# Moving the token shuffle's transfers to GpSimd's queue, reordering the sample states' transfers, and placing the norm later in ScalarE's order

### What does this kernel compute?

```python
def mixer(h, ssm0, ssd_buf0, cf_buf0, ...):
    z, xbc, dt, cf_a, cf_g = jnp.split(h @ w_in, [s1, s2, s3, s4], axis=-1)
    xbc, ssd_buf = causal_dwconv(xbc, ssd_buf0, ssd_conv_w, ssd_conv_b)      # width 4
    ...
    y, ssm = ssd_scan(xh, dt, A, B, C, ssm0)        # ssm0: one state of 32 x 64 x 128 per sequence
    y = rmsnorm((y + d_skip[:, None] * xh) * jax.nn.silu(z), ssd_norm_w)
    u = cf_a * jax.nn.sigmoid(cf_g)
    u, cf_buf = causal_dwconv(u, cf_buf0, cf_conv_w, cf_conv_b)              # width 31
    u = jax.nn.silu(layernorm(u, cf_ln_w, cf_ln_b))
    return jnp.concatenate([y, u], axis=-1) @ w_out, ssm, ssd_buf, cf_buf

# x = x + mixer(rmsnorm(x)); x = x + conv_ffn(rmsnorm(x)); rmsnorm(x)
```

### What does the change do?

The writes and reads of the shuffle and the store of the convolution's last rows move from SyncE's program into GpSimd's. GpSimd issues them between its pieces of the scan, in the queue that also loads the weights. SyncE keeps the sample states in stage 2, and issues the load into the buffer that was stored last ahead of its wait for the present sample's update and of that sample's store. In stage 3 the two norm rows of a strip stand behind the second and third eviction of z and no longer behind the first and second. In stage 1 the statistics of the third token tile come before the first projection, and those of the next three move forward among the projections.

```diff
@@ -105,6 +105,7 @@
 NORM_TILES = [("p", a + i * ((n + 1) // 2), (n + 1 - i) // 2) for a, n in PREFIX_TILES for i in range(2)] + [("m", a, 224) for a in range(0, TM, 224)]
 NPN = 6
 NNT = len(NORM_TILES)
+STAT_AT = {(0, 0): 3, (0, 3): 4, (1, 1): 5}
 NPS = 20
 MAIN_AT = (0, 3, 6, 9, 12)
 
@@ -588,11 +589,12 @@
 
         stat(0)
         stat(1)
+        stat(2)
         for t in range(3):
             for i in range(4):
                 prefix_tile(16 + i, t)
-                if t < 2 and i in (0, 1 + t):
-                    stat(2 + 2 * t + min(i, 1))
+                if (t, i) in STAT_AT:
+                    stat(STAT_AT[t, i])
             dt_tile(t)
         for s in range(NK):
             prefix_tile(s, 0)
@@ -977,14 +979,15 @@
         root0(0)
         E.wait_ge(prm_in, 0)
         act.activation(out=A_bc, in_=A_bc, func=AF.Exp).then_inc(*act_wrote.post("A"))
-        square(1)
-        root0(1)
+        for j in range(1, 3):
+            square(j)
+            root0(j)
         for t in range(2):
             for i in range(4):
                 prefix_copy(16 + i, t)
-                if i in (0, 1 + t):
-                    square(2 + 2 * t + min(i, 1))
-                    root0(2 + 2 * t + min(i, 1))
+                if (t, i) in STAT_AT:
+                    square(STAT_AT[t, i])
+                    root0(STAT_AT[t, i])
             dt_out(t)
         for s in range(16, 20):
             prefix_copy(s, 2)
@@ -1145,8 +1148,8 @@
                 act.activation(out=zs[i % 2][:, c0 - W0:c0 - W0 + n], in_=pb[BANK[("z", i, t)]][:, 0:n], func=AF.Silu).then_inc(*act_wrote.post(("z", i, t)))
                 for q in squares[t * len(squares) // 3:(t + 1) * len(squares) // 3]:
                     square_cf(q)
-                if t < 2:
-                    for q in applied[t::2]:
+                if t > 0:
+                    for q in applied[t - 1:t]:
                         norm_cf(q)
             if i > 0:
                 gated(i - 1)
@@ -1269,15 +1272,15 @@
                 x = dve.scalar_tensor_tensor(out=dst[:, k, a:a + n], in0=xst[j % NXS][:, k, 0:n], scalar=pn[:, k, 0:1], in1=rst0[j % 2][:, 0:n], op0=ALU.mult, op1=ALU.mult)
             x.then_inc(*dve_wrote.post(("h", j)))
 
-        normalise(0)
-        normalise(1)
+        for j in range(4):
+            normalise(j)
         E.wait_ge(cm_in, 0)
         dve.tensor_copy(out=cmb[:, 0:512], in_=cm[:, 0:512])
         dve.tensor_copy(out=sel[:, :], in_=sel_f)
         dve.tensor_copy(out=same_b, in_=cm[:, 528:544]).then_inc(*dve_wrote.post("consts"))
         E.wait_ge(act_wrote, "A")
         dve.tensor_scalar(out=A_bc, in0=A_bc, scalar1=-1.0, scalar2=None, op0=ALU.mult).then_inc(*dve_wrote.post("A"))
-        for j in range(2, NPN):
+        for j in range(4, NPN):
             normalise(j)
 
         def dt_tables_p():
@@ -1682,6 +1685,28 @@
                 E.wait_ge(mm_done, ("cc", s - 1, 3))
             pool.dma_start(out=ush[:, :, MU:MS], in_=st_cf[s].rearrange("p (g x) -> p g x", g=8)).then_inc(*hist_in.post(s))
 
+        def u_write(s):
+
+            E.wait_ge(dve_wrote, "uph0")
+            E.wait_ge(dve_wrote, ("u", s, 2))
+            pool.dma_start(out=o_cf[s], in_=stc).then_inc(*stc_out.post(s))
+            if s > 1:
+                E.wait_ge(ush_in, s - 2)
+            pool.dma_start(out=d_u[s % 2].rearrange("(p h) m -> p h m", p=128), in_=uph).then_inc(*uph_out.post(s))
+
+        def u_read(s):
+
+            E.wait_ge(uph_out, s)
+            if s > 0:
+                E.wait_ge(mm_done, ("cc", s - 1, 3))
+            pool.dma_start(out=ush[:, :, 0:MU], in_=d_u[s % 2].rearrange("(g q) m -> q g m", g=8)).then_inc(*ush_in.post(s))
+
+        def v_read(s):
+            E.wait_ge(vph_out, s)
+            if s > 0:
+                E.wait_ge(cf_in, s - 1)
+            pool.dma_start(out=mixcf[:, s, :], in_=d_v[s % 2].rearrange("(p h) m -> p (h m)", p=128)).then_inc(*cf_in.post(s))
+
         band_load(0)
         band_load(1)
         for s in range(NK):
@@ -1690,16 +1715,27 @@
             loads(NPS + 24 + 2 * s + NSLOT)
             for t in range(6):
                 point()
+                if t == 1 and s > 0:
+                    u_read(s - 1)
+                if t == 3 and s > 1:
+                    v_read(s - 2)
             if 0 < s < NK - 1:
                 band_load(s + 1)
-            if s > 0:
+            if s == 0:
+                u_write(0)
+            else:
                 for t in range(4):
                     point()
+                    if t == 0:
+                        u_write(s)
+        hist_load(NK - 1)
         loads(NPS + 24 + 2 * NK + NSLOT)
-        hist_load(NK - 1)
+        u_read(NK - 1)
+        v_read(NK - 2)
         for at in left:
             for p in at:
                 piece(*p)
+        v_read(NK - 1)
         stage_over(E, "pool", 2, END2)
 
         for i in range(NK):
@@ -1801,10 +1837,10 @@
                 sp.dma_start(out=o_pssm[:, g * 512:(g + 1) * 512], in_=hst[:, g, :]).then_inc(*pssm_out.post(g))
             elif what == "sm":
                 n_ = g * NSEQ + c
+                if n_ > 0:
+                    h0_load(n_ - 1 + NH0)
                 E.wait_ge(dve_wrote, ("h1", n_))
                 sp.dma_start(out=o_sssm[c, :, g * 512:(g + 1) * 512], in_=h0f[n_ % NH0]).then_inc(*h0_out[n_ % NH0].post(n_))
-                if n_ > 0:
-                    h0_load(n_ - 1 + NH0)
 
         left = iter(PIECES)
 
@@ -1814,48 +1850,12 @@
                     piece(*p)
                 break
 
-        def u_write(s):
-            E.wait_ge(dve_wrote, "uph0")
-            if s > 1:
-                E.wait_ge(ush_in, s - 2)
-            sp.dma_start(out=d_u[s % 2].rearrange("(p h) m -> p h m", p=128), in_=uph).then_inc(*uph_out.post(s))
-
-        def u_read(s):
-
-            E.wait_ge(uph_out, s)
-            if s > 0:
-                E.wait_ge(mm_done, ("cc", s - 1, 3))
-            sp.dma_start(out=ush[:, :, 0:MU], in_=d_u[s % 2].rearrange("(g q) m -> q g m", g=8)).then_inc(*ush_in.post(s))
-
-        def v_read(s):
-            E.wait_ge(vph_out, s)
-            if s > 0:
-                E.wait_ge(cf_in, s - 1)
-            sp.dma_start(out=mixcf[:, s, :], in_=d_v[s % 2].rearrange("(p h) m -> p (h m)", p=128)).then_inc(*cf_in.post(s))
-
         for s in range(NK):
-            point()
-            point()
-            if s > 0:
-                u_read(s - 1)
-            point()
-            point()
-            if s > 1:
-                v_read(s - 2)
-            point()
-            point()
-            E.wait_ge(dve_wrote, ("u", s, 2))
-            sp.dma_start(out=o_cf[s], in_=stc).then_inc(*stc_out.post(s))
-            u_write(s)
-            if s > 0:
-                for t in range(4):
-                    point()
-        u_read(NK - 1)
-        v_read(NK - 2)
+            for t in range(6 if s == 0 else 10):
+                point()
         for at in left:
             for p in at:
                 piece(*p)
-        v_read(NK - 1)
         sp.dma_start(out=o_cf_old, in_=st_cf_old).then_inc(*old_out.post(0))
         for e in stage_end:
             E.wait_ge(stage_end[e], 3)
```

### What did one profiled run look like?

The page is one execution under the profiler, slowest core; times in us unless marked ns, Lnnn a source line. Parts: engine busy times, 40 slices in busy tenths (PEclk is TensorE's granted clock), DMA queues, the critical chain, the costliest instruction groups (busy, mean ns, idle before and its releaser), DMA issues.

```text
span 2436.1 us, 39932 instructions; the slowest of 8 cores (2420.1 to 2436.1 us)
## 1 busy us (share of the span) xinstructions
PE 2230.5 (92%) x14684; PEld 1395.4 (57%) x14684; DVE 1274.1 (52%) x1681; ACT 942.6 (39%) x1944; POOL 626.7 (26%) x750
## 2 busy tenths in 40 slices
PE   4899999879799798797899989999999999999995
PEld 2577666545455454464466656666666666666653
DVE  3687555767576675476433355444421144432456
ACT  3666655434334343366500015444400044400442
POOL 0000010656566566232222211001101110011232
PEclk9999999999899898898899999999999999999997
DMA  9663454578698898562344535444444544445804
GB/s 211 124 129 54 65 76 71 121 135 119 132 131 126 141 137 115 113 111 39 77 106 106 107 73 83 78 73 72 68 71 72 80 74 78 64 65 85 138 15 147
DMA packets 168607, 236.48 MB, mean 97 GB/s; under 512 B 76832, under 2 KB 113824, under 8 KB 168352
## 3 DMA queue, kind: packets, MB, share of 16 engines
q0 software_dynamic: 61136, 137.73, 38.6%
q1 hardware_dynamic: 90640, 91.44, 15.4%
q10 hardware_dynamic: 16640, 4.75, 2.3%
HBM read 332.35 MB, written 42.64 MB: 154 GB/s over the span
## 4 chain that ended last, share of the span: by engine, by line
PE 71%; DMA 13%; DVE 6%; ACT 4%; POOL 3%; issue 2%; SPq 0%; ACTq 0%; DVEq 0%; POOLq 0%
PE pb L491 53%; PE pb L822 11%; DMA work<-st_ssm 7%; DMA o_sssm<-work 3%; ACT arena L1127 2%; PE pb L714 2%; PE pb L842 1%; DMA arena<-xT 1%; DVE work L1498 1%; POOL work L1638 1%; DMA arena<-d_u 1%; POOL work L1761 1%; DVE arena L1584 1%; DMA arena<-st_cf 1%; POOL work L1664 1%
## 5 line engine op out<-in xcount | busy, mean ns | idle before, releaser
L491 PE MATMUL pb<-arena,wsl 128*128 128x360 bf16 (+6 forms) x10080 | 1615.8, 322 | 53.4 <-ACT work L1145 15.2
L491 PEld LDWEIGHTS pb<-arena,wsl 128*128 128x128 bf16 x10080 | 988.7, 99 | 662.1 <-issue 94.3
L1329 DVE SCALAR_TENSOR_TENSOR work<-work,prm_s 128x1120 f32<-128x1120 bf16 (+2 forms) x304 | 415.9, 1370 | 439.2 <-ACT work L1217 324.5
L822 PE MATMUL pb<-arena,wsl 128*128 128x360 bf16 (+1 forms) x1728 | 265.9, 317 | 0.5 <-DVE arena L1574 0.5
L1201 ACT CAST work<-pb 128x362 bf16<-128x362 f32 (+1 forms) x172 | 79.0, 463 | 420.6 <-PE pb L491 405.1
L822 PEld LDWEIGHTS pb<-arena,wsl 128*128 128x128 bf16 x1728 | 169.0, 98 | 97.1 <-issue 0.8
L1559 DVE TENSOR_TENSOR arena<-arena,pb 128x360 f32<-128x360 f32 (+2 forms) x144 | 75.2, 531 | 229.4 <-PE pb L822 202.6
L1615 POOL DMA_DIRECT2D wsl<-w_up x86 | 45.6, 530 | 496.8 <-PE pb L491 467.9
L1615 POOL DMA_DIRECT2D wsl<-w_in x92 | 49.3, 539 | 277.5 <-PE pb L570 119.5
L1217 ACT ACTIVATE work<-work,prm_s 128x1120 f32<-128x1120 bf16 x86 | 113.5, 1322 | 15.8 <-ACT work L1209 7.8
L1664 POOL TENSOR_TENSOR work<-work,arena 128x512 f32<-128x512 f32 x64 | 73.1, 1142 | 171.0 <-ACT work L1063 170.9
(11 more groups left out here) (223 smaller groups left out, 2380.3 us busy)
## 6 DMA issues: line engine op xcount, KB each, us to landing
wsl<-w_in POOLq DMA_DIRECT2D x92, 512.0 KB, 7.7
wsl<-w_up POOLq DMA_DIRECT2D x86, 512.0 KB, 5.4
work<-st_ssm SPq DMA_DIRECT2D x64, 256.0 KB, 4.8
o_sssm<-work SPq DMA_DIRECT2D x64, 256.0 KB, 3.4
wsl<-w_out POOLq DMA_DIRECT2D x32, 512.0 KB, 6.9
wsl<-w_down POOLq DMA_DIRECT2D x32, 352.0 KB, 4.3
arena<-xT SPq DMA_DIRECT2D x20, 448.0 KB, 8.9
arena<-xT SPq DMA_DIRECT2D x16, 545.0 KB, 7.1
```

What stands on the lines that cost most here:

```text
L491: x = pe.matmul(pb[bank][:, 0:n], lhsT=w[:, k, :], rhs=rhs(k), start=(first and k == 0), stop=(last and k == nk - 1))
L822: x = pe.matmul(pb[b][:, 0:n], lhsT=w[:, k, :], rhs=gv[:, half * nb + k, a:a + n], start=(half == 0 and k == 0), stop=(half == 1 and k == ...
L1329: x = dve.scalar_tensor_tensor(out=dst[:, 0:n], in0=src[:, i:i + n], scalar=w[:, i:i + 1], in1=dst[:, 0:n], op0=ALU.mult, op1=ALU.add)
```

### How fast was the old version?

| | before |
|---|---|
| time, median of 3 runs | 2440.25 us (2436.06 to 2445.36) |
| profiled execution, its own time | 2437.46 us |
| its span on the slowest core | 2436.1 us |
| span of the 8 cores | 2420.1 to 2436.1 us |
| mean granted TensorE clock | 0.964 to 0.968 |
| TensorE matmul busy | 2230.5 us (92%) |
| VectorE, ScalarE, GpSimd busy | 1274.1, 942.6, 626.7 us |

### What happened to the run time?

Slower: a run takes 0.68% more time than it did.

| | before | after |
|---|---|---|
| time, median of 20 runs | 2440.35 us | 2456.97 us |
| time, median of the undisturbed ones among them (16 and 15) | 2438.7 us | 2451.9 us |
| ratio, runs compared | 1 | 1.0068 (95% interval 1.0039 to 1.0096) |
| span of the profiled execution, slowest core | 2436.1 us | 2447.4 us |
| stage 2, GpSimd's first work in it to the first eviction of z (median of 8 cores) | 590 us | 630 us |

The kernel became slower by 0.7%, about 17 us. The stages, and every median over the cores further down, are worked out from the rows of all eight cores. The change gave 26 us in stage 3 and lost 40 us in stage 2. All else stayed.

What follows compares the result with a forecast made beforehand. The prediction took TensorE to bound the kernel, except in the two stretches, in stages 2 and 3, where the change acts most. Its terms summed 28 + 8 + 14 + 2 = 52 us, so 2388 us, range 2340 to 2432 us.

Steps and rivals of the forecast that it cites:

- out of that order: Stage 2: the change takes the shuffle out of SyncE's order of loads; no cost of its own in the sum.
- GpSimd standing at the shuffle's waits: Stage 2, slower side: 4 us more wait per round delays queued loads, costs 64 us, about 2452 us; chance 0.10.
- The wait for states: Stage 2: earlier loads give back about half of TensorE's 55.5 us wait for the cast of a state, 28 us.
- The clock: Stage 2: fewer pauses raise the granted clock from 0.91, each hundredth worth some 5 us of matmuls; 8 us counted.
- the loop: Stage 3: one norm of at least 2.1 us leaves each strip's loop for 8 strips; 17 us at most, 14 counted.
- Stage 1: Stage 1: tiles are waited for wherever their statistics stand; moving those gains 2 us.
- The four gains that were forecast: States 28 us and clock 8 us in stage 2, norm 14 us in stage 3, statistics 2 us in stage 1.

### Why was the prediction wrong?

**The main cause.** Moving the shuffle's transfers into GpSimd's program costs more than the other parts of the change gain. That move alone made the kernel 3.7% slower (ratio 1.0374, 1.0337 to 1.0412); all of the change without it made it 1.9% faster (0.9808, 0.9761 to 0.9856); both together gave 0.7% slower (1.0068, 1.0039 to 1.0096).

**The step that failed** was the one that counted the shuffle as gone: the prediction took it "out of that order", SyncE's, and charged nothing for its new place in the sum. That the kernel could be slower stood in a sentence on GpSimd standing at the shuffle's waits, with a chance of 0.10. Its price (2452 us) was close to the 2457 measured, but by luck: it counted 4 us more of waits per round, 64 in all, and in the rounds GpSimd stood 7 us in all at such waits (median of the cores); 44 us more came at the last two reads, at the end of the stage, with no piece of the scan left behind them. Two other things cost time:

- *An issue is work on GpSimd, and it shifts what comes next.* A read of the shuffle takes GpSimd 0.6 to 1.0 us. Of a core's 32 reads 11 stood directly before the two products that GpSimd forms for the scan (R). There they moved the products on top of VectorE's build of the band matrix, the convolution's weights, for which TensorE waits. In one such place the build took 5.97 us instead of 2.70, and builds of more than 4.5 us rose from 9 to 107 of 384. The builds of one core rose from 116 to 152 us and TensorE's wait for them from 6 to 32. With the same reads issued one piece of the scan later, none directly before R, the builds fell to 120 us, the wait to 13, stage 2 from 630 to 585 us, and the ratio from 1.0068 to 0.9982 (0.9945 to 1.0019). The Trainium skill ("SBUF — State Buffer", section on the two separate sides) says that VectorE and GpSimd share a pair of ports as an exclusive lock, which one of them holds for a whole instruction while the other fully blocks. This trace agrees: an operation of 1.88 us took up to 6.25, and where it got in first GpSimd's product of 1.7 us took 3.35.
- *The end of the stage.* SyncE, rid of the shuffle, issued the 3.3 MB copy of the old rows early, and the last read of the gated values, beside it, landed after 30.8 us; and GpSimd's end of the stage, for which z waits, came only when its own last read had landed. From the last state's cast to z's first eviction, with which stage 3 begins, it took 72 us instead of 42. With the copy held back behind the last read, and the reads one piece later, it took 47 us, and the ratio was 0.9936 (0.9899 to 0.9973); with that last read on SyncE as well, 40 us.

**The wait for states: right.** The prediction counted 28 us back of TensorE's 55.5, from loads that go earlier and from a SyncE without the shuffle. With the shuffle left on SyncE and the rest changed, the median of the cores fell from 50 to 23 us, 27 back; in the changed kernel to 17, 33 back; with the shuffle's move alone it stayed at 47. So the load ahead of the store did it, and freeing SyncE of the shuffle added 6 us, less than the move cost.

**The clock: right without the move, the other way with it.** 8 us were counted for fewer pauses. With the shuffle left on SyncE, TensorE's waits in stage 2 fell from 94 to 70 us and its busy time by 14 us (499 to 485, clock 0.92 to 0.95); in the changed kernel the waits rose to 117 us and the busy time by 16 (515, clock 0.88).

**Stage 3: the loop right, the clock left out.** The prediction counted 14 us for a norm that leaves the loop of evictions; 26 were measured. TensorE's idle time fell by 14 us (29.8 to 15.9), as counted. Its busy time for the same strips fell by 12 us more (147.9 to 135.8), at a granted clock of 0.98 instead of 0.93, which the term put at nothing. No run had the norm's new place alone; with the shuffle's move alone stage 3 stayed at 177 us.

**Stage 1:** counted 2 us, measured none (432 and 433 us).

The four gains that were forecast sum to 52 us, and the kernel with the shuffle left on SyncE gained 47 (2440 x 0.0192). The forecast was one of that kernel, and that the sums are so close is in part luck: by the medians of the cores that kernel gained 39 us in stage 2, where 36 were counted, and 27 in stage 3, where 14 were. (These come from one execution each, the 47 from the slowest core of several.)

**Still open.** With reads later and the last read on SyncE, stage 2 is still 16 us longer than with all of the shuffle on SyncE. GpSimd is busy for 385 us of it instead of 343, and TensorE waits 13 us instead of 8 for sums that follow GpSimd's decay; that this is the rest is argued, not shown. Nor is it shown why a build that asks early in GpSimd's first product waits for the second as well, and one that asks late does not.

### What carries over to other kernels?

Before a transfer is moved to another engine's queue, look at what that engine runs next and against whom: half a microsecond of issue can shift its work onto another engine's, and the cost is many times the issue. Look also at what the freed queue will now start earlier, and what that meets. Ask of a change in parts what each part does alone: here the loss was in one part, and the others together were worth about what had been forecast.

### What did the runs show of the hardware that was not expected?

- GpSimd's end of a stage (a drain, then a counter) came only after the transfer it had issued last had landed: the drain ended 1.5 us after that landing, and z's first eviction came 3.2 us after it, on every core of seven kernels, with landings from 44 to 76 us after the last cast (medians) and drains of 4.3 to 25 us. With that transfer on SyncE's queue the drain took 2.8 us, and the wait ended with ScalarE's own write.
- Operations of GpSimd, one right behind the other, can all go ahead of a VectorE operation that had asked before the second began (two products of 1.72 and 1.71 us and a decay of 1.04, the operation 5.97); 0.6 us of shift decided whether it got in behind the first (2.70 us). In the changed kernel all 69 that asked within 0.4 us of the first product's start took more than 4.5 us, and none of the 25 that asked 0.8 us after it or later.
- A copy of 3.3 MB beside a read of 296 KB in another queue stretched that read to 30.8 us, from a median of 8.8 over all rounds; with the copy held back the same read took 12.7 us instead of 33.8 (medians of eight cores). The Trainium skill ("DMA: Bandwidth & Descriptors", section on issuing engines) says that transfers of all issuing engines run on the same 16 engines and interleave, and that issuing from several saves only sequencer time. The trace agrees with the first, with that number; the sequencer time that SyncE saves is here paid by GpSimd, 0.6 to 1.0 us a read.
